# Issuing the down weights of all experts from SP, in one queue with the up weights

## The chip, the cores and the metric

The kernel runs on one core of a Trainium2 chip. The metric is device time in microseconds (us) for one execution. Engines are named as in the profile: PE is TensorE (PEld its weight loads), ACT is ScalarE, DVE is VectorE, POOL is GpSimd, SP is SyncE; SPq and ACTq are the instruction queues of SP and ACT when they issue a DMA.

## What is computed

One layer of a streaming encoder step for 320 tokens (256 prompt, 64 sample) of width 1024: token mixing, cross-attention into a memory, and a mixture of 32 experts of which each token takes four. The change touches only the experts:

```python
def expert_block(args):
    eid, tk, wt = args
    xb = t[tk]
    uu = xb @ w_up[eid] + b_up[eid]            # 1024 -> 2048
    glu = jnp.minimum(uu[:, :D_FF], SWIGLU_LIMIT)
    lin = jnp.clip(uu[:, D_FF:], -SWIGLU_LIMIT, SWIGLU_LIMIT)
    act = glu * jax.nn.sigmoid(SWIGLU_ALPHA * glu) * (lin + 1.0)
    yb = act @ w_down[eid] + b_down[eid]       # 1024 -> 1024
    return yb * wt[:, None].astype(yb.dtype)
```

All weights are float32 and are read once: per expert 8 MiB of up weights and 4 MiB of down weights. The output is the sum over experts plus the residual, then a final RMSNorm.

## The kernel before

Until about 310 us the kernel does token mixing and attention. While that runs, SP already loads the up weights of experts 0 and 1 and the down weights of expert 0. Then `over_experts` walks the 32 experts (E = 32): experts 0 and 1 written out, a hardware loop over pairs 1 to 13, and the last four written out. Each expert takes up to 64 tokens at once.

Buffers. `upA` and `upB` hold 8 MiB each; even experts use `upA` (h = 0), odd ones `upB` (h = 1). Each is filled in four parts of 2 MiB (c_ = 0 to 3). There is one down buffer, `wdn`, of 4 MiB, filled in two halves of 2 MiB. The down weights of the last expert do not go there but into `wlast`, the second half of `upA`, in three parts.

Order on PE. It is written out by hand in `moe_tensor`. For expert e: `up_product` in four parts (L449, after each part `up_done` goes up by one), for odd e with `slots_turn` ahead and three `combine` calls (L470, L471) between the parts; `gather` for expert e + 1 (L426); then the down product of the expert before, first half (L463), `gather_turn` (L432), second half (L463; `down_done` goes up after each half); then `up_turn(e)` (L456). So the order of use of the weights is up(e), down(e-1), up(e+1), down(e), and so on. PE waits for the semaphores `up{A,B}_in{c_}` and `down_in{c_}`, which the DMAs raise when they land.

Order of the loads before. Two queues run side by side:

- SP (`moe_sync`) waits for `up_done` of part c_ of expert e and issues part c_ of expert e + 2 into the same place (L388). For e = E - 3 it waits, ahead of part 1, until both down halves of expert E - 4 are done. After the loop SP issues the two halves of down(E - 2) (L393), each when the half before has been used, then the three parts of down(E - 1) into `wlast` (L397), then the final norm's gain.
- ACT (`moe_act`) issues the two halves of down(e), for e = 1 to 29 (L636, 58 DMAs), each when the same half of down(e - 1) has been used, and between copying the up result out of PSUM (L624) and the down result (L602).

After the last down product (L463 from regionA) come `combine`, the final norm and the stores of the output.

In the profile, regionA and regionB are the up buffers (and `wlast`, in regionA), regionD is `wdn`, regionP holds the small tiles, ps is PSUM.

Of the kernel before, what the change touches and what calls it, by code (L numbers as in the profile page):

```python
# [41 lines left out]
E = 32  # L42
# [66 lines left out]
def build(nc, a, o):  # L109

    J = Jobs(job_table())
    with ExitStack() as ctx:
        sems = {}

        def S(name):
            if name not in sems:
                sems[name] = ctx.enter_context(nc.semaphore(name))
            return sems[name]
# [17 lines left out]
        def reg(at, n):  # L136
            return place(at, n, 0)
# [8 lines left out]
        wdn = reg(RD, 8192).rearrange("p (k f) -> p k f", k=KT)  # L146
# [198 lines left out]
        def up_src(e):  # L345
            src = a["w_up"]
            src = src[bass.ds(e, 1)] if not isinstance(e, int) else src[e:e + 1]
            return src.rearrange("a p k f -> p (a k) f")

        def down_src(e):  # L350
            src = a["w_down"]
            src = src[bass.ds(e, 1)] if not isinstance(e, int) else src[e:e + 1]
            return src.rearrange("a p k f -> p (a k) f")

        def over_experts(eng, one):

            one(0, 0, 0, True, False)
            one(1, 1, 0, False, False)
            with eng.Fori(1, PAIRS - 2) as i:
                for h in range(2):  # L360
                    one(i * 2 + h, h, i, False, False)
            one(E - 4, 0, PAIRS - 2, False, False)
            one(E - 3, 1, PAIRS - 2, False, False)
            one(E - 2, 0, PAIRS - 1, False, False)
            one(E - 1, 1, PAIRS - 1, False, True)

        @contextmanager
        def overflowing(eng):

            eng.wait_ge(S("overflow"), 1)  # L370
            with eng.If(eng.value_load(over_i[0:1, 0:1], min_val=0, max_val=1) > 0):
                yield
# [6 lines left out]
        def moe_sync(sp):  # L379
            def one(e, h, pair, first, last):  # L380
                if isinstance(e, int) and e + 2 >= E:
                    return
                for c_ in range(4):
                    if isinstance(e, int) and e == E - 3 and c_ == 1:

                        sp.wait_ge(S("down_done"), e * 2)
                    sp.wait_ge(S("up_done"), e * 4 + c_ + 1)
                    sp.dma_start((upA, upB)[h][:, 2 * c_:2 * c_ + 2, :], up_src(e + 2)[:, 2 * c_:2 * c_ + 2, :]  # L388
                                 ).then_inc(S(f"up{'AB'[h]}_in{c_}"), 16)
            over_experts(sp, one)  # L390
            for c_ in range(2):
                sp.wait_ge(S("down_done"), (E - 2) * 2 - 1 + c_)
                sp.dma_start(wdn[:, 4 * c_:4 * c_ + 4, :], down_src(E - 2)[:, 4 * c_:4 * c_ + 4, :]  # L393
                             ).then_inc(S(f"down_in{c_}"), 16)
            sp.wait_ge(S("up_done"), (E - 1) * 4)
            for c_, (k0, nk) in enumerate(LAST_DOWN):
                sp.dma_start(wlast[:, k0:k0 + nk, :], down_src(E - 1)[:, k0:k0 + nk, :]).then_inc(S(f"last_down_in{c_}"), 16)  # L397
            sp.wait_ge(S("up_done"), (E - 1) * 4 + 1)
            sp.dma_start(nfinal, a["norm_final"].rearrange("(a d) -> a d", a=1).broadcast_to([P, D])).then_inc(S("nf_in"), 16)
            with overflowing(sp):  # L400
                sp.wait_ge(S("down_done"), E * 2)
                with sp.Fori(0, E) as e:
                    for c_ in range(4):
                        sp.wait_ge(S("up_done"), (E + e * (NBLK - 1)) * 4)
                        sp.dma_start(upA[:, 2 * c_:2 * c_ + 2, :], up_src(e)[:, 2 * c_:2 * c_ + 2, :]
                                     ).then_inc(S(f"upA_in{c_}"), 16)
                    sp.wait_ge(S("down_done"), (E + e * (NBLK - 1)) * 2)
                    for c_ in range(2):
                        sp.dma_start(wdn[:, 4 * c_:4 * c_ + 4, :], down_src(e)[:, 4 * c_:4 * c_ + 4, :]
                                     ).then_inc(S(f"down_in{c_}"), 16)  # L410
                sp.wait_ge(S("up_done"), E * NBLK * 4)
            for i, (t0, n) in enumerate(TILES):
                sp.wait_ge(S("y"), i + 1)
                dst = o["y_p"][0, t0:t0 + n, :] if i < 2 else o["y_s"][0]
                sp.dma_start(dst, acc[0:n, i, :]).then_inc(S("y_out"), 16)
            sp.wait_ge(S("y_out"), 48)
            sp.wait_ge(S("k_out"), 16)
            sp.wait_ge(S("v_out"), 16)
            sp.wait_ge(S("states_out"), 32)
            sp.wait_ge(S("hist_out"), 32)  # L420
# [167 lines left out]
        def moe_act(act):  # L588
            def slots_read(pair, upper):

                for half in range(2):
                    col = NT + (upper if half else 0)
                    act.activation(gate_col[64 * half:64 * half + 64, :], ps[64 * half:64 * half + 64, 7, col:col + 1],  # L593
                                   ACT.Copy).then_inc(S("gate_col"), 1)
                act.activation(GT[:, :], ps[:, 7, 0:NT], ACT.Copy).then_inc(S("slots_read"), 1)
                act.wait_ge(S("gate_col"), pair * 2 + 2)

            def rows_read(n, h):

                r = slice(64 * h, 64 * h + 64)  # L600
                for n_ in range(2):
                    act.activation(Y[r, 512 * n_:512 * n_ + 512], ps[64 * n_:64 * n_ + 64, 6, :], ACT.Copy  # L602
                                   ).then_inc(S("y_whole"), 1)
                for n_ in range(2):
                    act.wait_ge(S("y_whole"), n * 2 + n_ + 1)
                    act.activation(YH[n_][r, :], Y[r, 512 * n_:512 * n_ + 512], ACT.Copy, scale=gate_col[r, :]  # L606
                                   ).then_inc(S("y_high"), 1)
# [4 lines left out]
            def one(e, h, pair, first, last):  # L612
                if h == 1:
                    act.wait_ge(S("slots_turned"), pair + 1)
                    act.wait_ge(S("combine"), pair * 3 + 3)
                    slots_read(pair, 1)
                if not first:
                    act.wait_ge(S("act"), e)
                if not last:
                    act.wait_ge(S("gathered"), e + 2)  # L620
                    act.activation(XG[:, :], ps[:, 7, :], ACT.Copy).then_inc(S("gather_read"), 1)  # L621
                    act.wait_ge(S("gather_turned"), e + 2)
                act.wait_ge(S("up_done"), (e + 1) * 4)
                act.activation(U[:, :], ps[:, 0:2, :].rearrange("p b f -> p (b f)"), ACT.Copy).then_inc(S("up_read"), 1)  # L624
                if first:
                    act.wait_ge(S("gates_turned"), 1)
                    act.activation(GtT, ps[64:96, 4, 0:NT], ACT.Copy).then_inc(S("GtT"), 1)
                else:

                    if last:  # L630
                        act.wait_ge(S("glu"), e * 2 + 2)
                        act.activation(sg, glu, ACT.Sigmoid, scale=1.702).then_inc(S("sigmoid"), 1)
                        act.activation(top8[:, 0, 0:1], nt1[:, 0:1], ACT.Sqrt, scale=0.0)

                    def load_down(c_):
                        act.dma_start(wdn[:, 4 * c_:4 * c_ + 4, :], down_src(e)[:, 4 * c_:4 * c_ + 4, :]  # L636
                                      ).then_inc(S(f"down_in{c_}"), 16)
                    behind = isinstance(e, int) and e >= E - 2
                    if not behind:
                        act.wait_ge(S("down_done"), e * 2 - 1)  # L640
                        load_down(0)
                    act.wait_ge(S("down_done"), e * 2)
                    if not behind:
                        load_down(1)
                    rows_read(e - 1, 1 - h)
                if not last:
                    act.wait_ge(S("glu"), e * 2 + 2)
                    act.activation(sg, glu, ACT.Sigmoid, scale=1.702).then_inc(S("sigmoid"), 1)
# [169 lines left out]
        def _(sp):  # L818
# [51 lines left out]
            for i in range(2):  # L870
                load(wdn[:, 4 * i:4 * i + 4, :], down_src(0)[:, 4 * i:4 * i + 4, :], f"down_in{i}")
            moe_sync(sp)


# [958 lines left out]
```

## Time and profile before

| | us |
|---|---|
| median of 3 runs | 1243.61 (1243.53 to 1249.03) |
| the profiled execution | 1248.1 |
| its span, first to last instruction | 1246.4 |

The execution that was profiled took 1248.1 us, 1.7 us more than its span. Stages: up to about 310 us token mixing and attention, from there to 1227.5 us the experts, then the closing combine, norm and stores. An average over the whole span therefore mixes two very different stages; the expert stage is read by windows of time. A DMA's time to landing is counted from its issue.

### The profile page before, as it was taken

To read this page: it belongs to the slowest core of one execution; us is meant where nothing else is said; L and a number is where in the kernel's file an instruction comes from. 1 tells how busy PE (TensorE), PEld (TensorE's weight loads), DVE (VectorE), ACT (ScalarE), POOL (GpSimd) and SP (SyncE) were. 2 spreads that over 40 slices of the span, in tenths; PEclk is the share of its full clock that TensorE was granted. 3 is DMA by queue.
4 is the path that set the end of the run, shared out by engine and by line. 5 is a ranking of instruction groups with operands and counts; after the bars stand their busy time and mean duration, and the time that the engine had idled before them with its cause. 6 is when DMAs were issued, how large, how long until landed. Compare 5 with 4: busy or idle time off the path is not lost.

```text
span 1246.4 us, 14797 instructions
## 1 busy us (share of the span) xinstructions
PE 1182.5 (95%) x5802; PEld 572.7 (46%) x5802; DVE 409.5 (33%) x733; ACT 305.4 (25%) x481; POOL 36.5 (3%) x90
## 2 busy tenths in 40 slices
PE   5999999998999999999999999998998999999993
PEld 3788869896333333333333333333333333333331
DVE  3533766723223131333223132231322231313133
ACT  6455244413111111221111212111111111111223
POOL 2001600000000000000000000000000000000000
PEclk9899999997999999999999999999999999999997
DMA  8650415367899999999999999999999999999991
GB/s 303 229 207 1 159 36 188 145 270 323 355 380 428 428 429 428 429 429 429 428 429 429 429 429 428 429 429 428 428 429 429 428 429 429 429 429 427 426 416 45
DMA packets 49985, 442.27 MB, mean 355 GB/s; under 512 B 3931, under 2 KB 16803, under 8 KB 25216
## 3 DMA queue, kind: packets, MB, share of 16 engines
q1 hardware_dynamic: 40464, 316.94, 61.7%
q10 hardware_dynamic: 8432, 121.66, 23.0%
q0 software_dynamic: 1056, 3.21, 0.7%
q8 instruction: 23, 0.38, 0.1%
q14 instruction: 10, 0.08, 0.0%
HBM read 438.06 MB, written 3.73 MB: 354 GB/s over the span
## 4 chain that ended last, share of the span: by engine, by line
PE 93%; DVE 2%; ACT 2%; another core or an unknown queue 1%; issue 1%; POOL 0%; DVEq 0%; POOLq 0%; ACTq 0%
PE ps L449 37%; PE ps L463 18%; PE ps L334 15%; PE ps L426 7%; PE ps L456 3%; PE ps L470 2%; PE ps L471 2%; PE ps L432 2%; PE ps L441 1%; PE ps L1743 1%; PE ps L1528 1%; PE ps L1700 1%; PE ps L1759 1%; PE ps L438 1%
## 5 line engine op out<-in xcount | busy, mean ns | idle before, releaser
L449 PE MATMUL ps<-regionB,regionP 128*64 128x512 f32 x1024 | 241.5, 615 | 12.3 <-DMA regionB<-in_w_up 12.3
L449 PE MATMUL ps<-regionA,regionP 128*64 128x512 f32 x1024 | 225.8, 598 | 6.0 <-DMA regionA<-in_w_up 5.2
L463 PE MATMUL ps<-regionD,regionP 128*64 128x512 f32 x992 | 224.8, 595 | 0.0
L725 DVE TENSOR_TENSOR regionP<-ps,regionP 128x512 f32<-128x512 f32 x32 | 22.1, 692 | 403.4 <-PE ps L432 403.4
L449 PEld LDWEIGHTS ps<-regionA,regionP 128*64 128x64 f32 x1024 | 72.1, 138 | 148.4 <-issue 138.0
L449 PEld LDWEIGHTS ps<-regionB,regionP 128*64 128x64 f32 x1024 | 69.6, 140 | 148.0 <-issue 133.0
L463 PEld LDWEIGHTS ps<-regionD,regionP 128*64 128x64 f32 x992 | 68.5, 137 | 129.2 <-issue 129.2
L719 DVE SCALAR_TENSOR_TENSOR roundedP<-regionP,roundedP 64x512 fp32r<-64x512 f32 x64 | 45.2, 746 | 162.6 <-ACT roundedP L606 161.9
L426 PE MATMUL ps<-regionP 128*64 128x512 f32 x384 | 90.5, 607 | 2.4 <-ACT regionP L1184 2.4
L621 ACT ACTIVATE regionP<-ps 128x512 f32<-128x512 f32 x31 | 18.5, 597 | 298.6 <-PE ps L426 298.6
L759 DVE TENSOR_TENSOR regionP<-ps,regionP 128x1024 f32<-128x1024 f32 (+1 forms) x48 | 58.5, 1220 | 97.4 <-PE ps L471 85.1
L334 PE MATMUL ps<-roundedP,roundedA 128*128 128x320 f32 x272 | 85.3, 314 | 1.3 <-DVE regionP L1376 1.3
L334 PE MATMUL ps<-roundedP,roundedD 128*128 128x320 f32 x224 | 69.7, 311 | 0.0
L602 ACT ACTIVATE regionP<-ps 64x512 f32<-64x512 f32 x62 | 36.6, 591 | 93.4 <-PE ps L463 92.7
L624 ACT ACTIVATE regionP<-ps 128x1024 f32<-128x1024 f32 x32 | 32.8, 1024 | 107.8 <-PE ps L432 105.0
L334 PE MATMUL ps<-roundedA 128*128 128x320 f32 x176 | 55.6, 317 | 1.4 <-DVE roundedA L1458 1.4
L426 PEld LDWEIGHTS ps<-regionP 128*64 128x64 f32 x384 | 28.0, 140 | 57.5 <-issue 57.5
L334 PEld LDWEIGHTS ps<-roundedP,roundedA 128*128 128x128 f32 x272 | 52.3, 192 | 1.5 <-DVE regionP L1376 1.5
L593 ACT ACTIVATE regionP<-ps 64x1 f32<-64x1 f32 x32 | 5.3, 165 | 168.7 <-PE ps L471 151.4
L470 PE MATMUL ps<-roundedP 128*128 128x512 f32 (+1 forms) x96 | 42.0, 437 | 3.0 <-DVE roundedP L719 3.0
L334 PEld LDWEIGHTS ps<-roundedP,roundedD 128*128 128x128 f32 x224 | 42.6, 190 | 0.0
L606 ACT ACTIVATE roundedP<-regionP 64x512 fp32r<-64x512 f32 x62 | 41.0, 709 | 0.4
(287 smaller groups left out, 1167.3 us busy)
## 6 DMA issues: line engine op xcount, KB each, us to landing
regionA<-in_w_up SPq DMA_DIRECT2D x64, 2048.0 KB, 41.9
regionB<-in_w_up SPq DMA_DIRECT2D x64, 2048.0 KB, 40.8
regionD<-in_w_down ACTq DMA_DIRECT2D x58, 2048.0 KB, 14.1
regionA<-in_w_in SPq DMA_DIRECT2D x4, 2048.0 KB, 13.9
regionD<-in_w_down SPq DMA_DIRECT2D x4, 2048.0 KB, 20.8
regionB<-in_w_mk SPq DMA_DIRECT2D x4, 1024.0 KB, 9.2
regionD<-in_w_mv SPq DMA_DIRECT2D x4, 1024.0 KB, 21.6
regionD<-in_w_out SPq DMA_DIRECT2D x4, 1024.0 KB, 12.5
```

Source lines behind the costliest of these rows:

```text
L334: ins = pe.matmul(out, l_, r_, start=start and n == 0, stop=stop and n == 2)
L426: ins = pe.matmul(ps[64 * hd:64 * hd + 64, at_bank, :], OH[:, i, SLOTS * h:SLOTS * h + SLOTS], Hm[:, i, 512 * hd:512 * hd + 512], start=(i ...
L432: ins = pe.transpose(ps[:, at_bank, 128 * q:128 * q + 128], XG[:, 128 * q:128 * q + 128], ident[:, :])
L449: ins = pe.matmul(ps[64 * half:64 * half + 64, n_, :], XTe[:, k % 4, k // 4, :], w[:, k, 1024 * half + 512 * n_:1024 * half + 512 * n_ + 512],
L456: ins = pe.transpose(ps[:, 2 + f // 4, 128 * (f % 4):128 * (f % 4) + 128], U[:, 128 * f:128 * f + 128], ident[:, :])
L463: ins = pe.matmul(ps[64 * n_:64 * n_ + 64, 6, :], rows[:, k, :], w[:, k, 512 * n_:512 * n_ + 512], start=(k == 0), stop=(k == KT - 1))
L470: pe.matmul(ps[0:n, at_bank + n_, :], GT[:, t0:t0 + n], YL[:, 512 * n_:512 * n_ + 512], start=True, stop=False)
L602: act.activation(Y[r, 512 * n_:512 * n_ + 512], ps[64 * n_:64 * n_ + 64, 6, :], ACT.Copy).then_inc(S("y_whole"), 1)
L606: act.activation(YH[n_][r, :], Y[r, 512 * n_:512 * n_ + 512], ACT.Copy, scale=gate_col[r, :]).then_inc(S("y_high"), 1)
L624: act.activation(U[:, :], ps[:, 0:2, :].rearrange("p b f -> p (b f)"), ACT.Copy).then_inc(S("up_read"), 1)
L719: ins = dve.scalar_tensor_tensor(YL[r, c0:c0 + 512], Y[r, c0:c0 + 512], gate_col[r, :], YH[n_][r, :].bitcast(F32), ALU.mult, ALU.subtract)
L759: dve.tensor_tensor(acc[0:n, i, :], ps[0:n, 4:6, :].rearrange("p b f -> p (b f)"), acc[0:n, i, :], ALU.add).then_inc(S("combined"), 1)
```

## The change

The two halves of down(e) for e = 1 to 29 are issued by SP in place of ACT. In SP's program they stand behind the four up parts of expert e + 2, with the same waits on `down_done` that ACT had. The wait ahead of part 1 at e = E - 3 is dropped. ACT keeps its wait for the second down half before it copies the down result. The loads of down(0), down(30) and down(31) stay as they are.

```diff
                 for c_ in range(4):
-                    if isinstance(e, int) and e == E - 3 and c_ == 1:
-
-                        sp.wait_ge(S("down_done"), e * 2)
                     sp.wait_ge(S("up_done"), e * 4 + c_ + 1)
                     sp.dma_start((upA, upB)[h][:, 2 * c_:2 * c_ + 2, :], up_src(e + 2)[:, 2 * c_:2 * c_ + 2, :]
                                  ).then_inc(S(f"up{'AB'[h]}_in{c_}"), 16)
+                if not first:
+                    for c_ in range(2):
+                        sp.wait_ge(S("down_done"), e * 2 - 1 + c_)
+                        sp.dma_start(wdn[:, 4 * c_:4 * c_ + 4, :], down_src(e)[:, 4 * c_:4 * c_ + 4, :]
+                                     ).then_inc(S(f"down_in{c_}"), 16)
...
-                    def load_down(c_):
-                        act.dma_start(wdn[:, 4 * c_:4 * c_ + 4, :], down_src(e)[:, 4 * c_:4 * c_ + 4, :]
-                                      ).then_inc(S(f"down_in{c_}"), 16)
-                    behind = isinstance(e, int) and e >= E - 2
-                    if not behind:
-                        act.wait_ge(S("down_done"), e * 2 - 1)
-                        load_down(0)
                     act.wait_ge(S("down_done"), e * 2)
-                    if not behind:
-                        load_down(1)
                     rows_read(e - 1, 1 - h)
```

## Rows read from the trace of the kernel before

**Rows 1.** The page: the span, and the bandwidth in 40 equal slices.
```profile
span 1246.4 us, 14797 instructions
...
GB/s 303 229 207 1 159 36 188 145 270 323 355 380 428 428 429 428 429 429 429 428 429 429 429 429 428 429 429 428 428 429 429 428 429 429 429 429 427 426 416 45
```

**Rows 2.** Windows: length, busy time of each engine, granted clock, DMA share, GB/s.
```profile
380.00:1180.00 800.00, 782.47 (x3664) 286.67 (x3662) 215.04 (x378) 143.21 (x239) 0.00 (x0) 0.99 1.01 428
...
1190.00:1205.00 15.00, 15.00 (x66) 5.27 (x64) 6.80 (x9) 1.40 (x4) 0.00 (x0) 1.00 1.00 426
262.00:274.00 12.00, 12.00 (x84) 12.00 (x83) 2.27 (x5) 1.42 (x3) 0.00 (x0) 1.00 1.01 431
314.00:334.00 20.00, 18.19 (x88) 7.22 (x86) 4.50 (x11) 3.96 (x5) 0.00 (x0) 0.92 0.97 410
```

**Rows 3.** Chain of waits, three first down halves: start us, us, what.
```profile
600.95 3.43 PE ps L463 x16
...
631.00 3.43 PE ps L463 x16
...
656.09 3.43 PE ps L463 x16
```

**Rows 4.** Waits of PE from 780 to 1190 us: total us, times, longest.
```profile
PE ps L449 <- DMA regionB<-in_w_up: 12.3, 4, 3.5
PE ps L449 <- DMA regionA<-in_w_up: 5.2, 3, 3.4
```

**Rows 5.** Chain of waits, two waits for a DMA and the work behind.
```profile
790.37 2.87 another core or an unknown queue
793.29 3.65 PE ps L449 x16
...
1143.41 2.26 another core or an unknown queue
1145.71 5.35 PE ps L449 x16
```

**Rows 6.** Window of the last of these pieces of work; columns as in rows 2.
```profile
1145.70:1151.10 5.40, 5.39 (x18) 1.75 (x20) 0.00 (x0) 0.00 (x0) 0.00 (x0) 0.68 1.01 431
```

**Rows 7.** Chain of waits at the end: down(29), up(31), a wait, down(31).
```profile
1178.72 3.43 PE ps L463 x16
...
1182.74 3.58 PE ps L463 x16
...
1188.53 3.58 PE ps L449 x16
...
1215.57 3.41 issue
1218.98 8.51 PE ps L463 x32
```

**Rows 8.** Timeline of ACT's and SP's queue, four DMA issues near the end.
```profile
1157.70 0.34 ACTq L636 DMA_DIRECT2D regionD<-in_w_down  x1
...
1162.13 0.43 SPq L388 DMA_DIRECT2D regionB<-in_w_up  x1
...
1182.20 0.33 SPq L393 DMA_DIRECT2D regionD<-in_w_down  x1
...
1187.69 0.43 SPq L397 DMA_DIRECT2D regionA<-in_w_down  x1
```

**Rows 9.** DMA issues, windows holding rows 8's issues in order, then 359.39: us to landing.
```profile
regionD<-in_w_down ACTq DMA_DIRECT2D x1, 2048.0 KB, 13.7
...
regionB<-in_w_up SPq DMA_DIRECT2D x1, 2048.0 KB, 33.1
...
regionD<-in_w_down SPq DMA_DIRECT2D x1, 2048.0 KB, 17.9
...
regionA<-in_w_down SPq DMA_DIRECT2D x1, 1024.0 KB, 27.2
...
regionD<-in_w_down ACTq DMA_DIRECT2D x1, 2048.0 KB, 7.2
```

## The prediction

> **What bounds the kernel now.** I read the page first, then windows of the expert stage, the chain of waits inside it, the waits of PE, and last the landing times of single DMAs. The bandwidth line of the page [rows 1] is uneven for 12 slices and then flat at 427 to 429 GB/s until slice 38: from about 375 us to the end of the weights the DMA engines never rest. One window over that stretch says the same, 428 GB/s at a DMA share of 1.01, and shows PE busy for 782 of 800 us [rows 2]. Two resources look full at once, so their paces for one expert must be compared.
>
> DMA: an expert has six pieces of 2 MiB, 12.58 MB, which at 428 GB/s take 29.4 us, 4.9 us a piece. PE: the first down half starts at 600.95, 631.00 and 656.09 [rows 3], so an expert takes 30.05 us where the next up product is odd (with the combine between) and 25.09 us where it is even: 55.1 us a pair against 58.7 for DMA. PE is the faster one. It runs ahead on what was loaded early, without one wait for a DMA until about 790 us, and then waits seven times, 17.5 us in all, always at an up product [rows 4]. So DMA sets the pace of the experts, although PE is nearly always busy. The order in which the pieces land then decides how much PE work is left when the last ones are in.
>
> That is seen at the end. Adding landing to issue [rows 8, 9]: the last part of up(31) lands at 1162.13 + 33.1 = 1195.2, the first half of down(30) at 1182.20 + 17.9 = 1200.1, and the last part of down(31) at 1187.69 + 27.2 = 1214.9. From 1195.2 to 1214.9 four pieces land, 4.9 us each: a ladder. The first half of down(29), from ACT's queue, landed at 1157.70 + 13.7 = 1171.4, well before up(31), though issued after its first part: the second queue lets down weights overtake up weights. PE began down(29) at 1178.72 and up(31) at 1188.53 [rows 7], and nothing at the end waits for a DMA: the wait of 3.41 us at 1215.57 ends at 1218.98, 4.1 us after the last weights are in.
>
> **What the change removes and adds.** 58 issues leave ACT, at 0.34 us each [rows 8]; ACT waits for PE around them, so nothing is gained there. SP gets 58 issues at 0.33 to 0.43 us. Their waits on down_done are met in the order in which PE does its work, up(e), down(e-1), up(e+1), so SP is never held at one wait while a later one is already met. I take both as zero; if SP were late by the 0.43 us of an issue, the DMA engines would still have pieces queued, and nothing would show. The dropped hold at e = 29 lets parts of up(31) into the queue earlier. Alone it moves no bytes sooner, since the engines are full.
>
> What does change is the order. In one queue down(e) stands behind all of up(e+2), yet PE needs down(e) before up(e+2). In steady state this means: when the first half of down(e) lands, PE has been waiting for it with up(e+2) already complete, and the place of the wait moves from the up product to the first down half. The DMA engines do not run dry meanwhile, because the second half of down(e) and all of up(e+3) have free buffers by then, about 24 us of work. So the same bytes are in at the same time as before; only their order differs.
>
> **The cost, at the end.** In SP's order the last pieces are up(31), down(29) first and second half, down(30) two halves, down(31) two pieces. Behind the first half of down(29) there are five pieces, 5 x 4.9 = 24.5 us. The end of the ladder at 1214.9 less 24.5 is 1190.4: the rung on which the first half of down(29) lands, where before it was in PE's hands at 1178.72. That is 11.7 us later, and the wait is real: without its waits for DMA PE would have been there at 1178.7 - 17.5 = 1161 or earlier. The second half lands one rung on, at 1195.3; PE reaches it 4.02 us after the first (1182.74 - 1178.72), at 1194.4, and waits 0.9 us more. From there to up(31) is 5.79 us [rows 7]: 1201.1 against 1188.53, 12.6 us late. Behind it everything is PE's own chain as before, 57.9 us from 1188.53 to the span's end at 1246.4. Nothing in it is given back: down(30) can be issued only when down(29) has been used, at about 1194, and lands by 1206, still before PE wants it at about 1221; down(31) lands by about 1216 and is wanted at about 1231. That cover is 15 us; a hole of 2 us in the ladder there costs nothing.
>
> One term is open, the clock behind the wait. After a wait of 2.26 us sixteen matmuls took 5.35 us, and after 2.87 us they took 3.65 [rows 5]; in the window of the former the granted clock was 0.68, a mix of 2.4 and 1.2 GHz [rows 6]. PE's wait ahead of down(29) will be about 2 to 3 us (58.7 less 55.1, less 0.9 for the second half), right among these. So the first half costs 0 or 1.8 us more, and if it does, the 0.9 us are inside it. The delay is 12.6 to 13.5 us; between two rows that are equally near I take 13. Span 1246.4 + 13 = 1259.4, and the profiled execution 1248.1 + 13 = 1261.1. The median lies 4.5 us under the profiled execution; the difference of the two kernels should not depend on that, because PE's waits before (17.5 us) leave room for it: 1243.6 + 13 = 1256.6, rounded to 1257.
>
> The other unknown is what one queue delivers. Where SP's loads ran alone they gave 426 GB/s late in the expert stage, 431 between 262 and 274 us, and 410 in a window at the start of the experts that holds their ramp [rows 2]. From 375 to 1190 us, 815 us, a rate of 426 costs 4 us and one of 431 gives back 6. I take 428, as the two queues have.
>
> The Trainium skill, "DMA: Bandwidth & Descriptors", section "Issuing engines are not separate DMA queues", says that all issuers' DMAs run on the same 16 engines, and that a second issuer saves only issue time. By it alone the change would be worth nothing, 1243.6 us; that counts bytes, while the sum above counts which bytes come first.
>
> **Rivals.**
>
> No change: the saved waits pay for the new one. For it: the 17.5 us of waits at up products disappear from the list, and the hold at e = 29 goes. Against it: the bytes in front of down(29) don't shrink. The most that any order could give is for PE to start down(31) as the last piece lands, 1214.9 in place of 1218.98, 4.1 us or 1239.5; any order that lets PE do up(31) before the last five pieces stays near 1243.6. It decides if down(29) lands by about 1179 after all, because pieces of one queue overtake each other. The rule of the Trainium skill's page above ends here too.
>
> Faster: one queue moves bytes faster than two. To make up 13 us over 815 us it needs 1.6%, 435 GB/s; to win 6 us beyond that, 438.5, for a time of 1237. The highest that SP alone shows is 431, giving 1251. The same page, section "Bandwidth", gives a ceiling of 435 GB/s; an estimate by it ends at about 1244, no gain.
>
> Slower still: one queue leaves holes between its DMAs. Unloaded, a down half landed after 7.2 us [rows 9], 2.3 more than a rung. If the queue lost a tenth of that on each of the 167 pieces of the 815 us, the time would be 1257 + 38 = 1295. For it: 410 GB/s in the ramp window. Against it: the ladder at the end is SP's alone and has no holes.
>
> **How the numbers follow.** The forecast has 0.75, no change 0.10, faster 0.05, slower still 0.10. About 6 us, 0.5%, is what a measurement of this kernel can tell from no change. The forecast and the slower rival lie above that: slower 0.85, same 0.10, faster 0.05. The forecast's own bounds are 1257 - 6 for a queue at 431 and 1257 + 4 for one at 426, with 2 us either way for the clock and 1 for the ladder: 1248 to 1264. Outside it lie most of the three rivals, and no more; that is the range.
>
> **What would show it.** Right: bandwidth still flat at 428; PE's waits for a DMA at the first down half (L463, regionD) and none or few at L449; the first of them earlier than 790 us, by the pace difference at about 600; landing of a down half some 25 us after issue, not 14, and of up parts about 25, not 42; up(31) starting at 1201; some 44 us from the last weights to the end, where there were 31.5. Wrong: down(29) in PE's hands before 1183, bandwidth at or above 433 or below 424, or DMA slices with holes.

## The result and the profile after

The median went from 1247.92 us (7 runs of the kernel before, measured beside it) to 1260.14 us (7 runs, 1254.74 to 1262.09). The ratio is 1.0105, 95% interval 1.0081 to 1.0129: 12 us slower by the medians and 13 by the ratio, where 13 were forecast. The profiled execution took 1262.0 us, its span 1260.3.

The page of the changed kernel: span, bandwidth in 40 slices, the one weight queue, the waits' line of the costliest groups, and the DMA issues with their median us to landing.

```profile
span 1260.3 us, 14820 instructions
...
GB/s 306 220 205 1 184 65 141 131 267 387 359 391 430 427 430 427 429 428 429 428 429 428 429 428 429 428 429 427 430 427 429 428 429 429 429 428 427 371 255 43
...
q1 hardware_dynamic: 48816, 438.58, 83.9%
...
L465 PE MATMUL ps<-regionD,regionP 128*64 128x512 f32 x992 | 232.1, 612 | 31.0 <-DMA regionD<-in_w_down 31.0
...
regionA<-in_w_up SPq DMA_DIRECT2D x64, 2048.0 KB, 25.1
regionD<-in_w_down SPq DMA_DIRECT2D x62, 2048.0 KB, 24.1
```

The same issues on the page of the kernel before, where the down halves had ACT's queue:

```profile
regionA<-in_w_up SPq DMA_DIRECT2D x64, 2048.0 KB, 41.9
...
regionD<-in_w_down ACTq DMA_DIRECT2D x58, 2048.0 KB, 14.1
```

All weights are in one queue now, and they move as fast as before: the line is flat at 427 to 430 GB/s, as in [rows 1]. What changed is who is late. A down half takes 24.1 us to land in place of 14.1 (one that was issued at 359.39 us, when little was under way, took 7.2 [rows 9]), an up part 25.1 in place of 41.9; both classes now stand in the same line. PE's waits for a DMA, all at up products before [rows 4], are all at the first or second down half (L463 is L465 here): 31.0 us in 18 waits against 17.5 in seven.

The window between the start of the flat stretch and 1180 us, and one behind the last of these waits (columns as in [rows 2]):

```profile
380.00:1180.00 800.00, 771.68 (x3620) 282.75 (x3618) 214.96 (x378) 142.04 (x237) 0.00 (x0) 0.99 1.01 428
1188.31:1193.60 5.29, 5.29 (x17) 1.65 (x18) 0.00 (x0) 0.00 (x0) 0.00 (x0) 0.69 0.52 220
```

428 GB/s in both kernels; PE did 10.8 us less work by 1180 us. The chain of waits of the changed kernel at the end, which answers to [rows 7]:

```profile
1163.98 24.20 DMA regionD<-in_w_down
...
1188.31 5.27 PE ps L465 x16
...
1194.17 3.58 PE ps L465 x16
...
1199.95 3.58 PE ps L451 x16
...
1227.00 3.41 issue
1230.41 9.85 PE ps L465 x32
```

Down(29) is issued at 1163.98 and lands 24.2 us later; PE starts it at 1188.31, before at 1178.72. Its first half runs 5.27 us in place of 3.43, at a granted clock of 0.69 (second window above). Up(31) starts at 1199.95, before at 1188.53. The second window also has the hole in the DMA row that the forecast allowed: 220 GB/s, because down(30) cannot be issued until down(29) is used. It is longer than the 2 us that were allowed: from 1190.9 to 1194.7 us only 52 GB/s move. Still nothing waits for it: both halves of down(30) run without a gap, and the wait ahead of down(31), 3.41 us as before, is not one for a DMA.

One caution in comparing two executions: the expert stage did not begin at the same time. The first half of down(1) is issued at 359.39 in the kernel before (the last issue in [rows 9]) and here at

```profile
355.96 4.50 SPq L390 DMA_DIRECT2D regionD<-in_w_down  x2
```

(timeline of SP's queue). Counted from there, up(31) starts after 844.0 us, before after 829.1 (1188.53 - 359.39): 14.9 us later. From up(31) to the end of the span it is 60.4 us against 57.9. Together 14.9 + 2.5 - 3.4 (the earlier beginning) = 14.0, the difference of the spans, 13.9, but for rounding. This count from down(1) to up(31) serves all experiments below, since it leaves out what the earlier stages and the closing do. It comes from one execution each; where a kernel was profiled twice below, its two counts differ by 1.2 us (experiments 3 and 7) and 0.2 us (5 and 8).

### The profile page after: what moved, and what is told of

Read it like the earlier page. It is cut to its first block, busy times and chain, and to the rows that moved or that the text cites. A ratio compares the mean times of both kernels' runs of the same rounds, so it can differ in the third digit from the quotient of the medians.

```text
span 1260.3 us, 14820 instructions
## 1 busy us (share of the span) xinstructions
PE 1183.3 (94%) x5802; PEld 572.5 (45%) x5802; DVE 409.4 (32%) x733; ACT 305.1 (24%) x481; POOL 36.5 (3%) x90
## 4 chain that ended last, share of the span: by engine, by line
PE 71%; DMA 23%; DVE 2%; ACT 2%; issue 1%; POOL 0%; SPq 0%; DVEq 0%; POOLq 0%; ACTq 0%
DMA regionD<-in_w_down 23%; PE ps L451 23%; PE ps L465 15%; PE ps L334 14%; PE ps L428 4%; PE ps L472 2%; PE ps L473 2%; PE ps L458 2%; PE ps L443 1%; PE ps L434 1%; PE ps L1736 1%; PE ps L1521 1%; PE ps L1693 1%; PE ps L1752 1%; PE ps L440 1%
## 5 line engine op out<-in xcount | busy, mean ns | idle before, releaser
L465 PE MATMUL ps<-regionD,regionP 128*64 128x512 f32 x992 | 232.1, 612 | 31.0 <-DMA regionD<-in_w_down 31.0
L451 PE MATMUL ps<-regionB,regionP 128*64 128x512 f32 x1024 | 235.4, 602 | 0.0
L465 PEld LDWEIGHTS ps<-regionD,regionP 128*64 128x64 f32 x992 | 69.5, 140 | 168.5 <-issue 131.9
L752 DVE TENSOR_TENSOR regionP<-ps,regionP 128x1024 f32<-128x1024 f32 (+1 forms) x48 | 58.5, 1219 | 104.4 <-PE ps L473 92.2
## 6 DMA issues: line engine op xcount, KB each, us to landing
regionA<-in_w_up SPq DMA_DIRECT2D x64, 2048.0 KB, 25.1
regionB<-in_w_up SPq DMA_DIRECT2D x64, 2048.0 KB, 24.4
regionD<-in_w_down SPq DMA_DIRECT2D x62, 2048.0 KB, 24.1
regionA<-in_w_in SPq DMA_DIRECT2D x4, 2048.0 KB, 13.9
regionD<-in_w_out SPq DMA_DIRECT2D x4, 1024.0 KB, 12.6
```

Source lines behind the costliest of these rows:

```text
L451: ins = pe.matmul(ps[64 * half:64 * half + 64, n_, :], XTe[:, k % 4, k // 4, :], w[:, k, 1024 * half + 512 * n_:1024 * half + 512 * n_ + 512],
L465: ins = pe.matmul(ps[64 * n_:64 * n_ + 64, 6, :], rows[:, k, :], w[:, k, 512 * n_:512 * n_ + 512], start=(k == 0), stop=(k == KT - 1))
L752: dve.tensor_tensor(acc[0:n, i, :], ps[0:n, 4:6, :].rearrange("p b f -> p (b f)"), acc[0:n, i, :], ALU.add).then_inc(S("combined"), 1)
```

## The experiments

Theory: the bytes arrive at the same pace; in one queue down(e) stands behind up(e+2), so PE falls behind the loads and has more work left when the last ones are in. It can only win this back at 1.85 us an expert. Rival A: only the order of the last pieces counts, with the dropped hold. Rival B: one queue carries less, or leaves holes.

**Experiments 1 to 4: the order in the one queue.** Everything stays on SP. `ups` holds the four waits and issues for the up parts of expert e + 2, `downs` the two for the down halves of expert e, both unchanged; from pair SWITCH on (14, 11, 8 and 0, that is from expert 28, 22, 16 and 1), `downs` goes ahead of `ups`.

```diff
-                for c_ in range(4):
...
-                if not first:
-                    for c_ in range(2):
...
+                if first:
+                    ups()
+                elif down_first:
+                    downs()
+                    ups()
+                else:
+                    ups()
+                    downs()
...
+            for lo, hi, down_first in ((1, min(max(SWITCH, 1), PAIRS - 2), False), (max(SWITCH, 1), PAIRS - 2, True)):
+                if lo < hi:
+                    with sp.Fori(lo, hi) as i:
...
+            down_first = True
+            one(E - 4, 0, PAIRS - 2, False, False)
+            one(E - 3, 1, PAIRS - 2, False, False)
```

Experiment 1, only for experts 28 and 29:

> One queue as in the changed kernel, but for the last two experts that issue both (28 and 29) the two down halves are issued ahead of the four up parts. Theory (the order leaves PE behind the loads, by some 13 us, and PE wins back only 1.85 us an expert, 29.4 of DMA less 27.6 of its own): down(27) is still waited for, so only two experts are won back, about 3 us; near 1257, ratio to before about 1.008, down(29) started by PE only 1 to 2 us earlier than in the changed kernel but without a wait. Rival A (only the order of the last pieces counts): all 13 us come back, ratio 1.000. Rival B (one queue carries fewer bytes a second than two, or leaves holes): nothing comes back, ratio 1.0105.

Experiment 2, from expert 22 on:

> The same, with the down halves ahead of the up parts from expert 22 on. Theory: eight experts at PE's own pace behind the wait at down(21), 4 x 55.1 + 1.8 = 222 us where the loads take 235; 13 us come back, near 1247, ratio about 1.000. Rival A: ratio 1.000 as well, but then e1 shows it already. Rival B: 1.0105.

Experiment 3, from expert 16 on:

> The same, from expert 16 on. Theory: the lag of PE is gone before the end, and waits for DMA come back at the up products of the last experts; the end is then set by the last piece of down(31), at about 1215 plus a hole of 3 us in the queue at expert 16, and by what PE does behind it: 19 us less than the changed kernel, some 5 less than before, near 1242, ratio about 0.9955. Rival A: 1.000. Rival B: 1.0105 or close under it.

Experiment 4, from expert 1 on:

> The same, from expert 1 on. Theory: at expert 1 SP holds up(3) until the first half of down(0) is used, at about 360 us, while the engines have nothing left from about 343: a hole of about 20 us in the DMA row between 335 and 365 that is never made up, since the engines are full from there on; waits of PE are at the up products, and the last weights land at about 1235, the time is about 1260, ratio about 1.01. Rival A and a theory in which the order of use is all that counts: at or below before, ratio 1.000 or less. Rival B: 1.0105 or more, but with the bandwidth under 428 all along in place of one hole.

**Experiment 5: the change of order without holes.** As experiment 3, but spread over two experts.

```diff
...
+                elif isinstance(e, int) and e in AHEAD:
+                    ups(range(0, AHEAD[e]))
+                    downs()
+                    ups(range(AHEAD[e], 4))
...
-            SWITCH = 8
+            SWITCH, AHEAD = 8, {16: 2, 17: 1}
...
```

> As the run that puts the down halves first from expert 16 on, but the change of order is spread over two experts: at 16 two up parts go ahead of the down halves, at 17 one, from 18 on none. The DMA row of the run before it has two short holes at the change of order, 4.9 us in all. Theory: the holes go, every landing behind them comes 4.9 us sooner, and as DMA sets the pace there the end does too; near 1238, ratio about 0.993. Rival (that run was at PE's own limit, not DMA's): no change, 0.997. Rival B (one queue carries less): nothing under 0.997.

**Experiment 6: the dropped hold alone.** The kernel before, with its two queues.

```diff
-                    if isinstance(e, int) and e == E - 3 and c_ == 1:
-
-                        sp.wait_ge(S("down_done"), e * 2)
```

> The kernel before, two queues, only without the wait ahead of up part 1 at expert 29, the other part of the change alone. Theory: the last up parts are queued sooner, but ACT's queue still gets its share, so down(29) lands in time and the end stays: ratio 1.000, within 0.003. Rival A (the order of the last pieces, set free by the dropped wait, costs the time): slower by several us, ratio 1.005 or more.

**Experiments 7 and 8: experiments 3 and 5 once more, side by side.**

> The run with the down halves first from expert 16 on, once more, beside the one without the two holes, since their intervals overlapped (0.9953 to 0.9985, and 0.9953 to 0.9993) though the trace puts up(31) 4.5 us earlier, counted from the first issue of down(1). Theory: a hole costs its full length, so this one is the slower by about 4 us, 0.0036. Rival: what is won there is lost behind it (the clock of the last products, 7 to 10 us for the same work), both at 0.997.

> The run without the two holes, once more, on the same chip. Theory: about 0.9935, under the other by 0.0036. Rival: the same as the other.

**What was measured.** The ratios are to the kernel before, timed beside each. For experiments 1 to 6 the theory had forecast 1.008, 1.000, 0.9955, 1.01, 0.993 and 1.000. The third column is the count introduced above, from one profiled execution each, the last what the profile has from there to the end of the span.

| kernel | ratio, 95% interval | down(1) issued to up(31), us | up(31) to the end, us |
|---|---|---|---|
| before | 1 | 829.1 | 57.9 |
| changed | 1.0105 (1.0081 to 1.0129) | 844.0 | 60.4 |
| 1: down first from 28 | 1.0063 (1.0036 to 1.0090) | 840.2 | 60.6 |
| 2: from 22 | 0.9994 (0.9976 to 1.0012) | 827.9 | 58.4 |
| 3: from 16 | 0.9969 (0.9953 to 0.9985) | 829.3 | 58.3 |
| 7: the same again | 0.9989 (0.9973 to 1.0004) | 828.1 | 60.7 |
| 4: from 1 | 1.0084 (1.0057 to 1.0111) | 843.3 | 56.4 |
| 5: from 16, no hole | 0.9973 (0.9953 to 0.9993) | 824.8 | 60.5 |
| 8: the same again | 0.9982 (0.9961 to 1.0002) | 825.0 | 58.5 |
| 6: two queues, no hold | 1.0001 (0.9985 to 1.0016) | 830.1 | 56.4 |

Experiments 1 and 2 have their last wait for a DMA ahead of the second half of down(27) and of down(21). The chain of waits of the changed kernel at the second halves of down(21) and down(27):

```profile
958.21 3.65 PE ps L465 x16
...
1134.41 3.65 PE ps L465 x16
```

The chain of experiment 1 at the second half of down(27), the first of down(29), and up(31):

```profile
1135.19 3.65 PE ps L486 x16
...
1186.36 3.43 PE ps L486 x16
...
1196.17 3.58 PE ps L472 x16
```

and of experiment 2, at the second half of down(21), the first of down(29), and up(31):

```profile
953.77 3.65 PE ps L486 x16
...
1170.34 3.43 PE ps L486 x16
...
1180.15 3.58 PE ps L472 x16
```

In both PE comes to down(29) with the weights there and the clock full (3.43 us for the first half). Behind its last wait PE runs at its own pace to the end. Experiment 1 takes 61.0 us from down(27) to up(31), where a pair at PE's pace and the 5.8 us from a second half to the next up product [rows 7] make 60.9. The changed kernel takes 65.5: the wait of 2.72 us and the 1.84 us of the slow half are the difference. As experiment 1 came to down(27) 0.8 us later in the count, its up(31) starts 3.8 us earlier (840.2 against 844.0); 2 x 1.85 is 3.7. Experiment 2 takes 226.4 us from down(21), and four pairs and 5.8 us make 226.2; the changed kernel takes 241.7. With the 0.7 us that it was ahead at down(21), its up(31) starts 16.1 us earlier (827.9), more than the 13 of its forecast and the 14.8 of 8 x 1.85. This is what a lag does that can only be worked off at PE's own pace, and not what rival A says: experiment 1 has the last pieces in the favourable order and still keeps some 8 of 13 us. Experiment 6 adds that the hold is worth nothing in the kernel with two queues, 1.0001. Rival B falls with experiments 2 and 3: one queue, all weights on SP, and no slower than before. ACT is rid of its 58 issues in them too, so that part of the change is not what costs the time either.

Experiment 4 has the order of use from the first expert on and is slow all the same, for a different reason. Its windows at the start of the expert stage (columns as in [rows 2]):

```profile
335.00:345.00 10.00, 10.00 (x38) 2.94 (x36) 2.44 (x2) 0.77 (x3) 0.00 (x0) 1.00 0.00 0
345.00:365.00 20.00, 20.00 (x100) 7.14 (x98) 5.35 (x9) 4.67 (x7) 0.00 (x0) 1.00 0.58 219
```

For ten microseconds at least no byte moves: up(3) has a free buffer, but SP is held until the first half of down(0) is used. From 300 to 380 us the kernel moves 291 GB/s, and 395 in experiment 2, whose expert stage began within 0.4 us of the same time: at 428 GB/s that is 19 us of loads, about the 20 that were forecast. From 380 us on it runs at 428 GB/s like the others and never makes up for it; its waits for a DMA, 32.5 us, are all at up products. Down halves ahead in the queue did no harm in experiments 2 and 3; here, where it stood empty meanwhile, they did.

The same on a small scale is seen in experiment 3, where the order changes. Its windows:

```profile
780.00:790.00 10.00, 9.17 (x47) 3.72 (x47) 0.69 (x1) 2.21 (x3) 0.00 (x0) 1.00 0.77 306
810.00:820.00 10.00, 10.00 (x52) 3.82 (x50) 0.69 (x1) 2.78 (x5) 0.00 (x0) 1.00 0.93 374
```

and the same windows of experiment 5, which fills the queue while the order changes:

```profile
780.00:790.00 10.00, 10.00 (x53) 4.55 (x51) 6.59 (x15) 3.14 (x5) 0.00 (x0) 1.00 1.01 429
810.00:820.00 10.00, 10.00 (x52) 3.66 (x50) 4.66 (x8) 3.04 (x5) 0.00 (x0) 1.00 1.00 426
```

Experiment 5 starts up(31) 4.5 us earlier than experiment 3, where holes of 4.9 us were expected (the bytes missing in the two windows of experiment 3 are 4.1 us at 428 GB/s). Its repeat, experiment 8, is 3.1 us earlier than the other's repeat, experiment 7. But the times do not show it: 0.9973 beside 0.9969, and 0.9982 beside 0.9989. The forecasts of 0.993 and of a difference of 0.0036 were misses. The means of the twelve executions of 7 and of 8 differ by 1.1 us; an estimate from their scatter gives 2.5 us either way, so 3.1 us is not ruled out. The last column does not explain it: the closing takes between 56.4 and 60.7 us with no pattern by kernel, 58.3 and 60.7 for experiments 3 and 7, 60.5 and 58.5 for 5 and 8. Nor does the one wait for a DMA that experiment 8 has close to the end, at the second half of down(30) (its timeline; in brackets the idle time ahead):

```profile
1207.90 3.65 PE L493 MATMUL ps<-regionD,regionP 128*64 128x512 f32 x16 [0.15 <-DMA regionD<-in_w_down]
```

That half was issued behind all of up(31), but it costs 0.15 us. What becomes of the missing 3 to 4 us is open. No version beats the kernel before by more than the 0.5% that the forecast named as measurable; experiments 3 and 5 with their repeats lie between 0.997 and 0.999, and the intervals of the repeats include 1.

## Why the prediction was right

**The place and the size.** The forecast put the first half of down(29) on the rung at 1190.4, 831.0 us after the first issue of down(1). It came after 832.2 (the wait ends at about 1188.2). Up(31) was to start 12.6 to 13.5 us late and started 14.9 late in that count, 11.4 by the clock of the two spans. The time itself, 1260.14, lies 3 us above the 1257 of the forecast because the kernel before, measured beside it, lay 4.3 us above the 1243.61 that the forecast started from.

**The waits.** They went from L449 to the down halves, all of them, and the first came where the pace difference was to bring it, at about 600: 2.66 us ahead of

```profile
600.92 5.35 PE ps L465 x16
```

(chain of waits). From there on there is one first half to wait for in every pair of experts, 58.7 us apart as the pace of DMA wants it: 11 waits at first halves make 26.5 us, seven at second halves 4.5, about 0.65 us each where 0.9 were worked out. Where a first half ran slow there is none at the second. The landing times came to 24.1 us for a down half, and 24.4 and 25.1 for the parts of the two up buffers, with 25 forecast for all. From the last weights (the third part of down(31), issued at 1199.11, landing 17.9 us later) to the end it is 43.3 us, with 44 forecast.

**The clock term.** It fell on its upper side: 5.27 us behind a wait of 2.72, and then, as worked out, no extra wait for the second half.

**The rivals.** That one queue carries more or less: 428 GB/s in the window of 800 us, no difference. That the saved waits pay for the new ones: 17.5 us of waits at up products did go, and 31.0 came, 13.5 more.

**What was off.** The prediction counted the pieces behind down(29) and held that any order that lets PE do up(31) before the last five pieces stays near 1243.6. Experiment 1 has up(31) ahead of all but four pieces and lies at 1.0063. What that sentence left out is that PE comes late itself: experiment 1 has no wait at down(29), yet 26.2 us of waits before it, and starts down(29) only 2.0 us earlier in the count than the changed kernel. The prediction's own sum is not touched by this, since it followed the changed kernel's order to the end.

And 2.5 us of the closing were not in the sum, which took the same 57.9 us behind up(31) for granted. The product of down(31) alone ran 9.85 us in place of 8.51; the other 1.1 us lie behind it, where the combine ran at a granted clock of 0.78 (1240.3 to 1248 us) and before at 1.00 (1227.5 to 1235 us). Together with the 1.9 us by which up(31) was later than forecast they were cancelled by an expert stage that began 3.4 us earlier, so that the span hit 1260.3 against 1259.4 in part by luck; the median over runs does not hang on that.

The rule of the Trainium skill, "DMA: Bandwidth & Descriptors", section "Issuing engines are not separate DMA queues", says that the DMAs of all issuers run on the same 16 DMA engines, and that a second issuer saves only the time it takes to issue. On bandwidth the traces agree: 428 GB/s from two issuers and from one. But by that rule alone nothing would have changed, and the ratio is 1.0105. What the second queue gave this kernel is seen in the landing times, 14.1 us for a down half where one queue takes 24.1: a second place in line.

## What to carry to other kernels

With the DMA engines full, moving the down loads from one queue to another changed no rate here, only who landed first. So take the last pieces, count back from the last landing, and see how much work stands behind each; and ask as well how late the compute engine comes to them. A load that is needed soon but can be issued only late (a single buffer) did well here in a queue of its own, and as well ahead of loads that are needed later; in the latter case make sure that the queue cannot run empty while its issuer waits. A lag of the compute engine is worked off only by the difference of the two paces, here 1.85 us an expert, so an order mended in the last two experts mended little.

## What was not expected of the hardware

The product of down(31), 32 matmuls behind a wait of 3.4 us in each execution, took 7.10 us in two of the ten profiled executions, and 8.51, 8.77, 8.80, 8.80, 9.85, 9.96, 9.98 and 10.04 in the others. The windows of two, the kernel before and the changed one (columns as in [rows 2]), show it as the granted clock (1.00 in the two that took 7.10 us):

```profile
1219.00:1227.50 8.50, 8.47 (x32) 2.76 (x32) 0.00 (x0) 0.00 (x0) 0.00 (x0) 0.83 0.00 0
```

```profile
1230.40:1240.30 9.90, 9.83 (x32) 3.12 (x32) 0.02 (x1) 0.03 (x1) 0.00 (x0) 0.72 0.00 0
```

The work and the wait ahead are the same; the mix of 2.4 and 1.2 GHz is not. It makes up to 2.9 us of difference from one execution to the next, which is the size of what the best of these kernels gained on the kernel before (3.9 us by the ratio of experiment 3, 1.4 by that of its repeat), and bounds what can be read from one profile.

The beginning of the expert stage varies in the same way. The first half of down(1) is issued between 352.2 us (experiment 2) and 359.4 us (the kernel before). In the three executions where it is at 359.0 or later (the kernel before, experiments 3 and 8) the granted clock was 0.89 between 30 and 60 us, in the other seven 1.00. Experiments 7 and 5 are the same kernels as 3 and 8 and began at 356.1 and 352.4, so this belongs to the execution and not to the change.
